# Packing the on-chip buffers from the first free 64-byte multiple instead of from a 2,048-byte line

**Profile.** The page is one execution under the profiler, slowest core; times in us unless marked ns, Lnnn a source line. Parts: engine busy times, 40 slices in busy tenths (PEclk is TensorE's granted clock), DMA queues, the critical chain, the costliest instruction groups (busy, mean ns, idle before and its releaser), DMA issues.

```text
span 2934.5 us, 36177 instructions
## 1 busy us (share of the span) xinstructions
PE 2888.8 (98%) x13036; PEld 2326.0 (79%) x13036; DVE 1132.6 (39%) x1660; ACT 1095.6 (37%) x1509; POOL 1283.8 (44%) x588
## 2 busy tenths in 40 slices
PE   8999999999999999999999999999999999999999
PEld 6888877888888888878888886665688888788887
DVE  4223157322312222135322215479789463432210
ACT  4332266332323222243323333457444344432321
POOL 4444444444444444443444443148633363344443
PEclk9999999999999999999999999999999999999999
DMA  4323322333333333332333332112222342133332
GB/s 152 93 93 102 99 87 77 95 93 100 94 100 93 100 95 93 98 108 85 95 100 102 92 89 86 45 51 68 77 78 72 94 144 72 59 99 98 93 94 81
DMA packets 80653, 267.50 MB, mean 91 GB/s; under 512 B 11168, under 2 KB 13216, under 8 KB 80560
## 3 DMA queue, kind: packets, MB, share of 16 engines
q1 hardware_dynamic: 77904, 262.01, 29.6%
q10 hardware_dynamic: 2656, 4.26, 0.5%
HBM read 263.09 MB, written 2.10 MB: 90 GB/s over the span
## 4 chain that ended last, share of the span: by engine, by line
PE 92%; DVE 4%; issue 2%; ACT 1%; POOL 1%; ACTq 0%; DVEq 0%; POOLq 0%
PE bank L430 27%; PE bank L431 27%; PE bank L432 27%; PE bank L476 1%; PE bank L478 1%; PE bank L477 1%; PE bank L2358 1%; PE bank L1498 1%; PE bank L1085 1%; POOL w_lo L418 0%; PE bank L2096 0%; PE bank L1507 0%; PE bank L2076 0%; PE bank L690 0%; DVE hq L2267 0%
## 5 line engine op out<-in xcount | busy, mean ns | idle before, releaser
L418 POOL TENSOR_TENSOR w_lo<-w_stage,w_hi 128x1024 fp32r<-128x1024 f32 (+1 forms) x448 | 1058.1, 2364 | 1427.1 <-ACT w_hi L394 1427.1
L430 PE MATMUL bank<-xg_hi,w_hi 128*128 128x512 f32 x2400 | 950.7, 396 | 16.1 <-DVE xg_lo L2716 11.7
L431 PE MATMUL bank<-xg_lo,w_hi 128*128 128x512 f32 x2400 | 936.0, 390 | 0.0
L432 PE MATMUL bank<-xg_hi,w_lo 128*128 128x512 f32 x2400 | 935.7, 390 | 0.0
L394 ACT ACTIVATE w_hi<-w_stage 128x1024 fp32r<-128x1024 f32 (+2 forms) x500 | 515.0, 1033 | 533.5 <-PE bank L432 489.5
L430 PEld LDWEIGHTS bank<-xg_hi,w_hi 128*128 128x128 f32 x2400 | 451.5, 188 | 141.4 <-issue 43.4
L431 PEld LDWEIGHTS bank<-xg_lo,w_hi 128*128 128x128 f32 x2400 | 451.9, 188 | 95.4 <-issue 4.1
L432 PEld LDWEIGHTS bank<-xg_hi,w_lo 128*128 128x128 f32 x2400 | 451.4, 188 | 95.0
L430 PE MATMUL bank<-h_hi,w_hi 128*128 128x512 f32 x880 | 342.3, 389 | 0.0
L431 PE MATMUL bank<-h_lo,w_hi 128*128 128x512 f32 x880 | 342.3, 389 | 0.0
L432 PE MATMUL bank<-h_hi,w_lo 128*128 128x512 f32 x880 | 342.3, 389 | 0.0
(11 more groups left out here) (462 smaller groups left out, 2971.2 us busy)
## 6 DMA issues: line engine op xcount, KB each, us to landing
w_stage<-w_up SPq DMA_DIRECT2D x220, 512.0 KB, 3.5
w_stage<-w_down SPq DMA_DIRECT2D x80, 512.0 KB, 3.5
w_stage<-merge SPq DMA_DIRECT2D x36, 512.0 KB, 3.5
w_stage<-w_down SPq DMA_DIRECT2D x40, 384.0 KB, 3.1
w_stage<-hg_qfg SPq DMA_DIRECT2D x12, 512.0 KB, 3.5
w_stage<-rec_r SPq DMA_DIRECT2D x8, 512.0 KB, 3.6
w_stage<-rec_y SPq DMA_DIRECT2D x8, 512.0 KB, 3.6
w_stage<-rec_out SPq DMA_DIRECT2D x8, 512.0 KB, 3.5
```

What stands on the lines that cost most here:

```text
L418: pool.tensor_tensor(w_lo[:, r, 0:w], w_stage[:, r, 0:w], f32(w_hi[:, r, 0:w]), ALU.subtract).then_inc(w_lo_ready, 1)
L430: pe.matmul(out, w_hi[:, r, c], hi, start=start, stop=False)
L431: pe.matmul(out, w_hi[:, r, c], lo, start=False, stop=False)
L432: return pe.matmul(out, w_lo[:, r, c], hi, start=False, stop=stop)
```

**Timings so far.**

| | before |
|---|---|
| time, median of 3 | 2936.36 us |
| profiled execution, its own time | 2936.36 us |
| its span | 2934.5 us |
| TensorE busy | 2888.8 us (98%) |
| TensorE weight loads | 2326.0 us (79%) |
| VectorE busy | 1132.6 us (39%) |
| ScalarE busy | 1095.6 us (37%) |
| GpSimd busy | 1283.8 us (44%) |
| main DMA queue, share of 16 engines | 29.6% |
| mean granted TensorE clock | 0.998 |

**Task.**

```python
def swiglu(x, w_in, w_out):
    g, u = jnp.split(x @ w_in, 2, axis=-1)
    return (jax.nn.silu(g) * u) @ w_out

h = x
for i in range(DEPTH):                       # DEPTH = 2
    h = h + 0.5 * swiglu(rms_norm(h, ffn1_norm[i]), ffn1_w_in[i], ffn1_w_out[i])
    hn = rms_norm(h, mix_norm[i])
    m = recurrent_mixer(...) if i % 2 == 0 else spatial_gating_mixer(...)
    h = h + m
    h = h + 0.5 * swiglu(rms_norm(h, ffn2_norm[i]), ffn2_w_in[i], ffn2_w_out[i])
h = rms_norm(h, final_norm)
...
```

**Modification.** The order of the buffers and the alignment of the first.

The small tiles no longer lie ahead of the large ones; the large ones start at the first multiple of 64 bytes, the small ones follow `rstd`, and `aux` and `work` come behind them. No instruction, shape, semaphore or transfer is added or taken away.

```diff
-    LINE = 2048
-    cursor = [-(-nc.sbuf_base // 128) * 128]
+    base = -(-nc.sbuf_base // 64) * 64
+    cursor = [base]
...
-    s5p = place("s5p", [P, 16, 16])
-    ident_r = place("ident_r", [P, P], F32R)
-    soft = place("soft", [P, 4, KD])
-    c8 = place("c8", [P, 2, KD])
-    rcol = place("rcol", [P, 4])
-    eps = place("eps", [P, 1])
-    cursor[0] = -(-cursor[0] // LINE) * LINE
     x = place("x_res", [P, KD, T])
     xg_hi = place("xg_hi", [P, KD, T], F32R)
     xg_lo = place("xg_lo", [P, KD, T], F32R)
...
     rstd = place("rstd", [P, T])
+    par = place("par", [P, NPAR])
+    ones = place("ones", [P, P])
+    eps = place("eps", [P, 1])
+    rcol = place("rcol", [P, 4])
+    ident_r = place("ident_r", [P, P], F32R)
+    s5p = place("s5p", [P, 16, 16])
+    c8 = place("c8", [P, 2, KD])
+    gain12 = place("gain12", [P, KD])
+    eps2 = place("eps2", [P, 1])
+    soft = place("soft", [P, 4, KD])
+    ident = place("ident", [P, P])
     aux = cursor[0]
     cursor[0] += 8192
     work = cursor[0]
     h_hi = place("h_hi", [P, KF, T], F32R)
     h_lo = place("h_lo", [P, KF, T], F32R)
-    par = place("par", [P, NPAR])
-    ones = place("ones", [P, P])
-    ident = place("ident", [P, P])
-    gain12 = place("gain12", [P, KD])
-    eps2 = place("eps2", [P, 1])
```

**Outcome.** Slower: a run takes 0.61% more time than it did.

| | before | after |
|---|---|---|
| time, median | 2936.95 us (4 runs) | 2955.53 us (4 runs) |
| ratio, with 95% interval | | 1.0061 [1.0044, 1.008] |
| profiled execution: time, span | 2936.36, 2934.5 us | 2960.48, 2958.7 us |
| mean granted TensorE clock in it | 0.998 | 0.996 |
| TensorE busy | 2888.8 us | 2917.1 us |

The account below looks back on a forecast made before the run. The prediction took TensorE to bound the kernel from end to end, with 92% of the chain of waits. It summed 2936.4 + 0 to 1 us to 2937 us, between 2931 and 2952.

Parts of the forecast that it names:

- a trial of every shift: In the kernel before, yh_hi and yh_lo rows straddle a 2,048-byte line, yet passes start every 0.23 us, median 389 ns.
- the moving operand's term: On TensorE, rows straddling a 2,048-byte line add nothing over some 10,800 passes of 512 columns: 0.
- strongest way to slower: On TensorE, starts shifted by 64 or 128 bytes make 10,800 passes 1% (2.3 ns) longer: about 2961 us; slower had 0.20.
- The ring had slack: Weights' side: a unit feeds passes for 5.4 us, its load lands in 3.5 us; slower loads stay hidden, at most 1 us.

**Why the prediction was wrong.**

The prediction was 2937 us, in a range of 2931 to 2952, with 0.69 on the same time within 0.2%; the kernel took 2955.53 us, 0.6% more than before.

**The main cause.** The time from one of the kernel's float32r passes (128 x 128 weights, 512 columns) to the next depends on where the streamed rows start relative to the weight slices. Call the rows' start less the slice's start, in bytes, the distance. The change kept the distance for xg (0 modulo 512) and altered it for h and all that is laid over `work` (192 modulo 512), because 3,776 bytes of small tiles (par to ident in the diff) came between the weights and `work`. The passes on h went from 0.2267 to 0.2333 us, 2,640 x 6.67 ns = 17.6 us, and up to 25.0 us with the 1,104 others in that region. Moving `work` alone by 64 bytes, to a distance of 256, brought 0.2267 us and 2937.38 us back. Moving everything by 64 bytes, which leaves all distances, left the passes on xg at 0.2267 and those on h at 0.2333 us, and the time at 2956.71 us. Moving `w_hi` and `w_lo` alone by 320 bytes slowed the passes on xg, which kept its address, to 0.2333 us, for 2996.62 us. Where this kernel swaps the roles, so that a slice of xg is the weights and the ring is streamed, the same two buffers in that run took 0.2290 us: neither buffer's address is slow by itself.

**The step that failed.** The prediction took one row as a trial of every shift, the recurrent mixer's yh, which lies 1,024 bytes past a 2,048-byte line and runs at 0.2267 us. From it the prediction put the moving operand's term at 0; it measured 6.67 ns on each pass on h, 17.6 us in all. The trial was sound for what it tested: a row that straddles a line costs nothing, and xg, which straddles one in the kernel after, still runs at 0.2267 us. But 1,024 is a distance of 0 modulo 512, the same as for the kernel's other main products. Every pass on xg, h and yh in the kernel before stood at that one distance, so none of its rows could price another. The prediction looked at each address by itself and never at the weights' and the rows' together.

**The rival that came near did so by luck.** The prediction's strongest way to slower was that a start shifted by 64 or 128 bytes makes each of 10,800 passes 1% longer, for 2961 us. The longer pass was right, but it was 2.9% (0.2333 / 0.2267), on up to 3,744 passes, and it did not come from the shift of a start by itself: xg was shifted by 128 bytes and lost nothing. The rival is near the measured time since its two errors nearly cancel, as 10,800 x 2.3 ns is 25 us too. The range ended 3.5 us short of the measured time, and short of this rival's 2961 us as well.

**What held.** The ring had slack: loads land in 3.5 us as before, ScalarE's copies take 1032 ns and GpSimd's subtractions 2361 ns, and no new wait for the weights shows. TensorE carries 92% of the chain of waits in both kernels, and most of the slower passes came out in the time: 18.6 us of at most 25.0. No other engine's busy time rose by more than 0.1 us.

**What stays open.** Why the distance counts was not isolated. In the kernel after, a weight load on h starts with the pass ahead of its own and lasts 187 ns of that pass's 233 ns, so the reads of the weights and of the rows overlap in every pass. Weight loads of the kernel after:

```profile
269.92 0.19 PEld L430 LDWEIGHTS bank<-h_lo,w_hi 128*128 128x128 f32 x1
270.16 0.19 PEld L431 LDWEIGHTS bank<-h_hi,w_lo 128*128 128x128 f32 x1
```

Its matmuls over the same time:

```profile
269.92 0.39 PE L429 MATMUL bank<-h_hi,w_hi 128*128 128x512 f32 x1
270.15 0.39 PE L430 MATMUL bank<-h_lo,w_hi 128*128 128x512 f32 x1
```

The load for the pass of 270.15 starts at 269.92, with the pass before it. That these two reads get in each other's way fits all runs, but it is inferred: no run took the load away. Nor is it shown why, with the weights 320 bytes further on and h at a distance of 384, the first feed-forward layer took 0.2333 us a pass and the four others 0.2323. The Trainium skill (SBUF — State Buffer, "Who interferes with whom") gives TensorE two read ports, one for the moving operand and one for the weight load, and calls them independent. If the time of a pass did not depend on how the two reads lie to each other, moving the weights alone should have left the passes on xg at 0.2267 us. They took 0.2333 us, and the measurement decides.

**What to carry to other kernels.**

Where TensorE is the bound, pin the placement of stationary and moving tiles relative to each other, here at a multiple of 256 bytes, and do not let small tiles slip between them; 64 bytes of padding ahead of `work` was worth 18 us here, and the worst placement tried cost 62 us. Before and after any change of layout, read the time from the start of one pass to the start of another a few dozen passes on: 0.2333 in place of 0.2267 us is hardly seen in one duration and plain over 48. And before a row of the kernel is taken as a trial of the change, ask whether it differs from the others in the quantity that the change alters.

**What the runs showed of the hardware that was not expected.**

Time from one float32r pass to the next, with 128 x 128 weights and 512 columns at the full granted clock, by the distance in bytes from the start of the weight slice to the start of the streamed rows:

| distance modulo 512 | 0 | 64 | 128 | 192 | 224 | 256 | 320 | 384 | 448 |
|---|---|---|---|---|---|---|---|---|---|
| us per pass | 0.2267 | 0.2290 | 0.2323 | 0.2333 | 0.2333 | 0.2267 | 0.2290 | 0.2323 or 0.2333 | 0.2333 |

The figure at 320 is from the layers in which a slice of xg is the weights and the weight ring is streamed. At 384 the passes took 0.2323 us on h in four layers and on o, and 0.2333 us on h in the first layer and on yh, sgy and m; apart from these last, distances that differ by 256 cost the same: 0 and 256, 64 and 320, 128 and 384, 192 and 448. Weights and rows each at a multiple of 64 but not of 128 run at 0.2267 us if the distance is 0. A row may straddle a 2,048-byte line at no cost (xg in the kernel after, 0.2267 us). Distances of 32, 96, 160, 288 and 352, and other shapes and types, are not shown.
